# Gate columns in a chunk of their own, and an unpermuted buffer for the compression windows

**Profiler page.** The page is one execution under the profiler, slowest core; times in us unless marked ns, Lnnn a source line. Parts: engine busy times, 40 slices in busy tenths (PEclk is TensorE's granted clock), DMA queues, the critical chain, the costliest instruction groups (busy, mean ns, idle before and its releaser), DMA issues.

```text
span 1212.6 us, 18637 instructions
## 1 busy us (share of the span) xinstructions
PE 1082.9 (89%) x7868; PEld 970.6 (80%) x7868; DVE 539.6 (44%) x852; ACT 375.4 (31%) x678; POOL 232.4 (19%) x323
## 2 busy tenths in 40 slices
PE   5799998797878898999696898999999999999696
PEld 4798897665754567778574888999999999999596
DVE  2738864436157775324219426323323322221542
ACT  2523463334224572011013124322322321111531
POOL 5696612160056003220400000000000000000000
PEclk8899999898757999677577898999999999999898
DMA  9222364440030007000000231322323313223021
GB/s 223 73 71 70 107 175 168 134 139 0 1 157 36 1 2 172 10 1 1 9 36 5 55 103 36 105 84 92 105 71 104 104 63 96 96 96 104 1 70 71
DMA packets 94390, 92.35 MB, mean 76 GB/s; under 512 B 25054, under 2 KB 88740, under 8 KB 92900
## 3 DMA queue, kind: packets, MB, share of 16 engines
q1 hardware_dynamic: 82496, 66.17, 18.9%
q0 software_dynamic: 6304, 18.06, 4.7%
q10 hardware_dynamic: 5508, 6.95, 1.7%
HBM read 80.30 MB, written 12.94 MB: 77 GB/s over the span
## 4 chain that ended last, share of the span: by engine, by line
PE 76%; DVE 14%; ACT 4%; DMA 2%; issue 2%; POOL 1%; SPq 1%; ACTq 0%; DVEq 0%; POOLq 0%
PE psum L808 46%; PE psum L841 4%; PE psum L756 3%; PE psum L787 2%; PE psum L1248 2%; PE psum L1246 2%; PE psum L1180 2%; PE psum L949 1%; PE psum L1161 1%; PE psum L1059 1%; PE psum L1205 1%; PE psum L1046 1%; PE psum L1250 1%; PE psum L1105 1%; DVE arena L2159 1%
## 5 line engine op out<-in xcount | busy, mean ns | idle before, releaser
L808 PE MATMUL psum<-x_hi,w_hi 128*128 128x260 f32 x960 | 274.1, 285 | 12.9 <-DVE x_lo L1841 7.1
L808 PE MATMUL psum<-x_lo,w_hi 128*128 128x260 f32 x960 | 273.4, 285 | 0.0
L808 PE MATMUL psum<-x_hi,w_lo 128*128 128x260 f32 x960 | 272.6, 284 | 0.0
L808 PEld LDWEIGHTS psum<-x_hi,w_hi 128*128 128x128 f32 x960 | 182.4, 190 | 13.9 <-DVE x_lo L1841 7.6
L808 PEld LDWEIGHTS psum<-x_lo,w_hi 128*128 128x128 f32 x960 | 182.6, 190 | 0.1
L808 PEld LDWEIGHTS psum<-x_hi,w_lo 128*128 128x128 f32 x960 | 182.7, 190 | 0.0
L1834 DVE TENSOR_TENSOR w_lo<-ring,w_hi 128x2048 fp32r<-128x2048 f32 (+1 forms) x42 | 94.1, 2240 | 187.8 <-ACT w_hi L1373 187.8
L1373 ACT ACTIVATE w_hi<-ring 128x2048 fp32r<-128x2048 f32 (+1 forms) x42 | 78.4, 1868 | 118.4 <-PE psum L808 118.4
L716 POOL DMA_DIRECT2D out_y_prompt<-arena x4 | 2.2, 540 | 525.9 <-DVE arena L2440 525.9
L756 PE MATMUL psum<-ident,arena 128*128 128x128 f32 (+4 forms) x398 | 66.6, 316 | 39.3 <-DVE arena L2172 13.3
L756 PEld LDWEIGHTS psum<-ident,arena 128*128 128x128 f32 (+4 forms) x398 | 49.6, 158 | 63.5 <-DVE arena L2172 25.1
(11 more groups left out here) (379 smaller groups left out, 1952.9 us busy)
## 6 DMA issues: line engine op xcount, KB each, us to landing
ring<-in_w_gate SPq DMA_DIRECT2D x11, 1024.0 KB, 5.2
ring<-in_w_up SPq DMA_DIRECT2D x11, 1024.0 KB, 5.3
ring<-in_w_down SPq DMA_DIRECT2D x8, 1024.0 KB, 5.3
ring<-in_w_in SPq DMA_DIRECT2D x14, 512.0 KB, 5.6
rwkv_factors<-arena ACTq DMA_DIRECT2D x4, 1024.0 KB, 8.1
ring<-in_cmp_w SPq DMA_DIRECT2D x4, 1024.0 KB, 5.5
arena<-rwkv_factors SPq DMA_DIRECT2D x4, 1024.0 KB, 10.4
ring<-in_w_ple_gate SPq DMA_DIRECT2D x4, 1024.0 KB, 5.2
```

Source lines behind the costliest of these rows:

```text
L808: mm(pss[h][:, 0:hi - lo], w[:, k, j * P:(j + 1) * P], x[:, k0 + k, lo:hi], start=(start and k == 0 and i == 0), stop=(stop and last))\
```

**Timings so far.**

| | us |
|---|---|
| median of three runs | 1214.26 (1214.13 to 1223.08) |
| the profiled execution, its own time | 1214.26 |
| its span in the profile | 1212.6 |
| TensorE matmul busy | 1082.9 (89%) |
| TensorE weight load busy | 970.6 (80%) |
| VectorE busy | 539.6 (44%) |
| ScalarE busy | 375.4 (31%) |
| mean granted TensorE clock | 0.897 |

**Reference program.**

```python
z = h @ lp['w_in']
q, kv_new, kw_new, gl, xr = jnp.split(z, [c1, c2, c3, c4], axis=-1)   # 512, 512, 256, 24, 1792 columns
...
xw = jnp.transpose(rows, (0, 2, 1, 3)).reshape(B * G, L, hd)
k1 = w1.reshape(CMP_BLOCK, hd, CMP_HIDDEN)
hcv = lax.conv_general_dilated(xw, k1, (CMP_STRIDE,), 'VALID', dimension_numbers=('NWC', 'WIO', 'NWC'))
...
gates = jax.nn.sigmoid(gate_logits.astype(jnp.float32)).astype(q.dtype).reshape(B, Tq, G, R, 3)
```

**Modification.** The key/value chunks have 256 columns again, and the gate logits are computed from a chunk of their own of 24 columns, without a split of the weights, by plain fp32 products with the rounded input and with its remainder; two sigmoids read one PSUM bank. The ring's slots are 2048 columns long instead of 2112. `xcmp` holds the rows in their order, so that ScalarE writes contiguous columns and the window products read every eighth column. The parts of the diff that only rename sizes are left out.

```diff
-        xcmp = new(2 * XCMP).rearrange("p (v i w) -> p v i w", v=2, i=8)
+        xcmp = new(2 * XCMP).rearrange("p (v n) -> p v n", v=2)
...
-        chunks = [("xr", i) for i in range(7)] + [("kv", i) for i in range(3)]
+        chunks = [("xr", i) for i in range(7)] + [("kv", i) for i in range(3)] + [("gates", 0)]
...
-                            mm(ps[0:m, 0:KVC], x[:, k, t * P:t * P + m], w[:, k, :], start=(k == 0 and i == 0), stop=last)\
+                            mm(ps[0:m, 0:256], x[:, k, t * P:t * P + m], w[:, k, :], start=(k == 0 and i == 0), stop=last)\
                                 .then_inc(pe.done, pe.tick(*names))
+
+            def gates_chunk():
+                eng.wait_ge(*at(("got", ("gates", 0))))
+                w = slot(("gates", 0))
+                ps = open_("gates_p")
+                for t in range(QT + 1):
+                    m = P if t < QT else NB
+
+                    for k in range(KD):
+                        for i, x in enumerate((early_x_hi, x_lo)):
+                            last = t == QT and k == KD - 1 and i == 1
+                            mm(ps[0:m, t * GATES:(t + 1) * GATES], x[:, k, t * P:t * P + m].bitcast(F32), w[:, k, 0:GATES], start=(k == 0 and i == 0), stop=(k == KD - 1 and i == 1))\
+                                .then_inc(pe.done, pe.tick(*(["gates_p", ("used", ("gates", 0))] if last else [])))
...
             kv_chunk(2)
             head_sums("kks", 0, 3)
+            gates_chunk()
             q_chunk(0)
...
+                xv = xcmp[:, v, :].rearrange("p (w i) -> p w i", i=8)
...
-                        mm(pss[m][:, 0:NWIN], slot(c)[:, l % 8, m * P:(m + 1) * P], xcmp[:, v, l % 8, l // 8:l // 8 + NWIN], start=(l == 0), stop=(l == 15))\
+                        mm(pss[m][:, 0:NWIN], slot(c)[:, l % 8, m * P:(m + 1) * P], xv[:, l // 8:l // 8 + NWIN, l % 8], start=(l == 0), stop=(l == 15))\
...
-                if c == 2:
-                    for t in range(QT + 1):
-                        m = P if t < QT else NB
-                        eng.activation(gate[0:m, t, :], bank(f"kv{c}_{t}")[0:m, KV - c * KVC:KVC], ACT.Sigmoid)\
-                            .then_inc(ac.done, ac.tick(("free", f"kv{c}_{t}"), "gates"))
...
             hi_of_chunk(("q", 1))
+            eng.wait_ge(*at("gates_p"))
+            ps = bank("gates_p")
+            eng.activation(gate[:, 0:QT, :], ps[:, 0:QT * GATES].rearrange("p (t n) -> p t n", t=QT), ACT.Sigmoid)\
+                .then_inc(ac.done, ac.tick())
+            eng.activation(gate[0:NB, QT, :], ps[0:NB, QT * GATES:(QT + 1) * GATES], ACT.Sigmoid)\
+                .then_inc(ac.done, ac.tick("gates", ("free", "gates_p")))
...
-                        w0 = (g * PAIR_SEQ + s0 * P) // 8
-                        eng.activation(xcmp[:, v, :, w0:w0 + n // 8].rearrange("p i w -> p w i"), bank(f"pair{v}{g}{s0}")[:, 0:n].rearrange("p (w i) -> p w i", i=8), ACT.Copy)\
+                        col0 = g * PAIR_SEQ + s0 * P
+                        eng.activation(xcmp[:, v, col0:col0 + n], bank(f"pair{v}{g}{s0}")[:, 0:n], ACT.Copy)\
                             .then_inc(ac.done, ac.tick(("free", f"pair{v}{g}{s0}")))
```

More of the change, by code:

```diff
@@ L42 @@
 NEG = -1e30
-KVC = 264
-NW = XCMP // 8
 EPS = 1e-6
@@ L134, in build @@
         NSLOT = 3
-        SLOT = KD * KVC
-        ring = sb("ring", [P, NSLOT, SLOT])
+        ring = sb("ring", [P, NSLOT, 8 * 256])
         XR = sb("XR", [P, XF, 1 + NT])
@@ L235, in build @@
         staged = Place(cache_at + KD * NT)(2048)
[L236 to L239, removed]
+        early_w_hi = (rounded("early_w_hi0", [P, 2048], "arena", early.at),
+                      rounded("early_w_hi1", [P, 2048], "arena", cache_at + KD * NT + 2048))
+        shift_d = Place(cache_at + KD * NT + 4096)(NT)
+        assert early.at % 8 == 0 and early.at + 2048 <= qT_end and cache_at + KD * NT + 4096 + NT <= kn_end
         def factors_of(t):
@@ L289, in build @@
         w_hi = rounded("w_hi", [P, 2, 2048], "XR")
-        w_lo = rounded("w_lo", [P, NSLOT, SLOT], "ring")
+        w_lo = rounded("w_lo", [P, NSLOT, 2048], "ring")
         pst = xr_flat[:, 4096:4096 + 5 * PLE].rearrange("p (t n) -> p t n", t=5)
@@ L323, in slot @@
         def slot(c, n=256):
-            return ring[:, slot_of[c], 0:2048 // n * n].rearrange("p (k n) -> p k n", n=n) if n != KVC else ring[:, slot_of[c], :].rearrange("p (k n) -> p k n", n=n)
+            return ring[:, slot_of[c], :].rearrange("p (k n) -> p k n", n=n)
         early_chunks = [c for c in chunks if c[0] in ("xr", "kv", "q")]
@@ L332, in split_parts @@
             if c in early_chunks:
-                n = SLOT if c[0] == "kv" else 2048
-                return ring[:, slot_of[c], 0:n], early_w_hi[early_chunks.index(c) % 2][:, 0:n], w_lo[:, slot_of[c], 0:n]
+                return ring[:, slot_of[c], :], early_w_hi[early_chunks.index(c) % 2][:, :], w_lo[:, slot_of[c], :]
             n = (FT - 16) * 256 if c[0] == "wd" and c[2] == 2 else 2048
@@ L398, in _ @@
                 if kind == "kv":
-                    eng.dma_start(slot(c, KVC), kp(a["w_in"][0], C_KV + KVC * c[1], KVC))\
+                    eng.dma_start(dst, kp(a["w_in"][0], C_KV + 256 * c[1], 256))\
+                        .then_inc(sem(key), sp.landed(key, mark))
+                elif kind == "gates":
+                    eng.dma_start(dst[:, :, 0:GATES], kp(a["w_in"][0], C_GATE, GATES))\
                         .then_inc(sem(key), sp.landed(key, mark))
@@ L830, in kv_chunk @@
                 _, w1_, w2_ = split_parts(("kv", c))
-                w1_, w2_ = (w.rearrange("p (k n) -> p k n", n=KVC) for w in (w1_, w2_))
+                w1_, w2_ = (w.rearrange("p (k n) -> p k n", n=256) for w in (w1_, w2_))
                 for t in range(QT + 1):
@@ L1426, in kv_rows @@
                     eng.wait_ge(*at(f"kv{c}_{t}"))
-                    n = min(KVC, KV - c * KVC)
-                    eng.activation(zkv[0:m, t, c * KVC:c * KVC + n], bank(f"kv{c}_{t}")[0:m, 0:n], ACT.Copy)\
+                    eng.activation(zkv[0:m, t, c * 256:(c + 1) * 256], bank(f"kv{c}_{t}")[0:m, 0:256], ACT.Copy)\
                         .then_inc(ac.done, ac.tick(("free", f"kv{c}_{t}"), "zkv"))
-                if c == 2:
-                    for t in range(QT + 1):
-                        m = P if t < QT else NB
-                        eng.activation(gate[0:m, t, :], bank(f"kv{c}_{t}")[0:m, KV - c * KVC:KVC], ACT.Sigmoid)\
-                            .then_inc(ac.done, ac.tick(("free", f"kv{c}_{t}"), "gates"))
             def sigmoids(f):
@@ L1574, in _ @@
                         eng.wait_ge(*at(f"pair{v}{g}{s0}"))
-                        w0 = (g * PAIR_SEQ + s0 * P) // 8
-                        eng.activation(xcmp[:, v, :, w0:w0 + n // 8].rearrange("p i w -> p w i"), bank(f"pair{v}{g}{s0}")[:, 0:n].rearrange("p (w i) -> p w i", i=8), ACT.Copy)\
+                        col0 = g * PAIR_SEQ + s0 * P
+                        eng.activation(xcmp[:, v, col0:col0 + n], bank(f"pair{v}{g}{s0}")[:, 0:n], ACT.Copy)\
                             .then_inc(ac.done, ac.tick(("free", f"pair{v}{g}{s0}")))
             eng.wait_ge(*at("pe_t"))
-            eng.activation(xcmp[:, :, :, NW - 2:NW].rearrange("p v i w -> p v w i"), bank("pe_t")[:, 0:32].rearrange("p (v w i) -> p v w i", v=2, i=8), ACT.Copy)\
+            eng.activation(xcmp[:, :, G * PAIR_SEQ:XCMP], bank("pe_t")[:, 0:32].rearrange("p (v n) -> p v n", v=2), ACT.Copy)\
                 .then_inc(ac.done, ac.tick(("free", "pe_t"), "xcmp"))
```

**After the run.** The kernel now needs 4.0% more time.

The changed kernel takes 1263.48 us (median of four runs, 1261.69 to 1265.99) against 1214.20 us for the kernel before in the same comparison: 1.040 times as long, 95% interval 1.034 to 1.047. The profiled execution took 1256.04 us with a span of 1254.3 us, 41.7 us above the span before.

What follows compares the result with a forecast made beforehand. The prediction took the chain of waits between 190 and 300 us to run mostly through TensorE. Gates +9.6 us, copies -3 us and strided reads +10 us summed to +17 us, 1231 us, range 1217 to 1249.

Steps and rivals of the forecast that it cites:

- the layout: Compression's `xcmp` buffer: contiguous copies give -3 us, strided window reads cost +10 us.
- the gate columns: Gates moved out of the key/value chunks into products of their own: net +9.6 us.
- work added to TensorE: Between 190 and 300 us the chain of waits runs mostly through TensorE, so added work is paid almost in full.
- The three shorter key/value chunks: Key/value chunks shrink from 264 to 256 columns: about 0.45 us less each, 1.3 us in all.
- the 3.3 us wait for the bank of the gate sigmoids: First q chunk waited 3.3 us for a bank the gate sigmoids held; claimed to end behind the new products.
- the copies become contiguous: ScalarE's 12 eviction copies in the compression: from 9.46 us to about 6.5 us, -3 us.
- The price of a strided read: Window products on TensorE pay half of ScalarE's 1.8 times penalty: 380 ns a record instead of 270, +7 us first half.
- The second half of the window products: Adds as much as the first half, but TensorE idles 5.6 us after it for VectorE: about +3 us remain.
- The price of the gate products: 80 plain fp32 products, 103 ns a record: 13.2 us for 64 full tiles, perhaps 1 us more for the small tile.
- The way to a slightly faster kernel: Strided reading free, new products half price, eviction saving stays: about -1 us, 1213 us; chance of within 1% 0.21.

**Why the prediction was wrong.**

The forecast was slower by 17 us, 1231 us with a range to 1249; the kernel became 49 us slower, 1263 us. The direction and the two causes were right, the sizes of both were too small: the layout was forecast at +7 us (10 lost on the reading, 3 won on the copies) and the gate columns at +9.6 us.

The main cause is the strided read: TensorE reads every eighth column of the buffer, and a window record then takes 577 ns instead of 270, with 128 such records. With the layout changed alone the kernel took 1236.86 us, 1.024 times the kernel before, and the first large attention product came 26.5 us later. The other cause is the gate products: alone they gave 1230.62 us, 1.018 times, and a delay of 18.3 us. With both the delay was 44.5 us, so the parts add up.

- That work added to TensorE is paid almost in full: right. The 23.4 us of gate products delayed the q chunk behind them by 18.2 us, and the rest is the bank wait and the shorter chunks ahead, about as expected.
- The three shorter key/value chunks: priced at 0.45 us each, measured 0.39 us (14.76 to 14.37).
- That the 3.3 us wait for the bank of the gate sigmoids would end behind the new products: right. It is gone with the gate chunk, and still there with the layout changed alone.
- That the copies become contiguous and give back 3 us: near. The median copy went from 1133 to 597 ns; the window products gained about 2 us on the copies' start.
- **The price of a strided read failed.** The prediction took ScalarE's scattered write (1.8 times its contiguous form), let TensorE pay half of that with no measurement for the half, and came to 380 ns a record. Measured were 577 ns, 2.1 times. ScalarE's penalty was no guide for TensorE's: with the reading step swept from 1 to 8 columns in one kernel, the records took 270, 285, 423, 567 and then 560 to 577 ns, which follows the number of 16-byte pieces touched. This step alone was short by about 200 ns in each of 128 records.
- The second half of the window products: the prediction let 5.6 us of idle time absorb part of a growth of 7 us and kept 3 us, where its own numbers leave 1.4. About 10 us were absorbed, but the growth was 19.6 us, so about 10 us stayed on the path.
- **The price of the gate products failed too**, though not by the record's price at full clock: 103 ns was forecast and 112 measured. After about 6 us of products with 24 moving columns (columns multiplied with each stationary block that is loaded) the granted clock fell to 1.2 GHz, and a record took 213 ns; the 160 records took 23.4 us where 14.2 were forecast. With 128 columns in the full tiles the same number of records kept 2.4 GHz and took 15.2 us.
- The way to a slightly faster kernel (free strided reading, and gate records at half the price) met neither of its conditions.

The delay of 44.5 us at the first large attention product is 41.7 us in the span of the profiled executions, and the timed median is 49 us up. Most of the gap between 41.7 and 49 is that the profiled execution of the changed kernel was a quick one: it took 1256.04 us at a mean granted clock of 0.900, and the four timed ones 1261.69 to 1265.99 us at 0.888 to 0.896. What stays open is why the clock differs from one execution to the next, and where 2.8 us come back behind that product.

**What to carry to other kernels.**

Before a layout is changed so that one engine writes contiguously, count the 16-byte pieces that the other engine's reads then touch (shown here for TensorE's fp32 reads), and how often each element is read: here 12 copies were made once, but 64 products (128 records) read the buffer. A small set of columns that rides along in a wide product costs next to nothing (8 columns in 264 were worth 0.4 us a chunk), and as a product of its own it pays every weight load anew (160 here) and may run at half the clock. Price such thin products at both clock levels.

**What the runs showed of the hardware.**

- A record of TensorE's plain fp32 product with 321 moving columns of 4 bytes took 270 ns when it read them side by side, 285 ns at a step of 2 columns, 423 ns at step 3, and 560 to 577 ns at steps 4 to 8, all at the full clock; the slow ones were slow with and without DMA traffic.
- The granted clock fell to half while the trace shows TensorE busy without a gap, with products of 24 moving columns; with 128 columns it did not, and more work took less time (15.2 against 23.4 us).
- ScalarE's copies of 512 fp32 elements a partition from PSUM took 1096 to 1161 ns with a scattered destination and 593 to 616 ns with a contiguous one.
